# A two-layer hybrid trunk on eight cores: norm transposes and the convolution branch's transposes by DMA, folded weights kept in DRAM, first loads reordered

## What was changed

- The second norm of every pass, and the first norm of the passes of layer 1, are transposed by DMA from ScalarE's queue straight into hT; DVE makes the scaled tile hb, with the gain broadcast in gB, and GpSimd only the inverse root. The first norm of layer 0 stays on TensorE.
- cn is transposed by DMA into hT; SiLU then works in place there.
- The folded w_out of each layer is written to DRAM in the first sequence and read back in the second, without w_pw, w_pool and the fold.
- The conv_w load is split in two per quarter; x chunks 4 to 15 of the first sequence load from GpSimd's queue; at the start the bias loads come early, and w_pw, w_pool and w_out wait for the last pieces of pbuf.
- The first w_down chunk is loaded after the last transpose of the second norm.

```diff
+    wo_d = nc.dram_tensor("wo_scratch", [L, 128, 8 * D], BF16).ap()
...
+    gB = alloc("gB", [128, D], F32, rD(8192))
+    c = rD()
+    hb_more = [alloc("hbm%d" % i, [128, D], BF16, c) for i in range(4)]
...
     def hb_of(tag, tc):
+        if tag[0] == 2:
+            return (hb_main + hb_more)[tc % 8]
...
+    def by_dma(tag):
+        return tag[0] == 2 or tag[0] == 1 and tag[2] > 0
+
+    def hb_ring(tag):
+        return 8 if tag[0] == 2 else 4
+
     def hb_on_act(tag, tc):
-        return tc % 2 == 1 if tag[0] == 1 else tc % 4 == 3
+        return tc % 2 == 1
...
-            e.dma_start(out=wlF[32 * c4:32 * c4 + CW, :, :],
-                        in_=conv_w_d[:, :, c4 * NG:(c4 + 1) * NG].rearrange("l k g -> k l g")).then_inc(d_wl[i].sem, 16)
+            for k0, k1 in ((0, 16), (16, CW)):
+                e.dma_start(out=wlF[32 * c4 + k0:32 * c4 + k1, :, :],
+                            in_=conv_w_d[:, k0:k1, c4 * NG:(c4 + 1) * NG].rearrange("l k g -> k l g")).then_inc(
+                    d_wl[i].sem, 16)
+
+    def x_load(e, s, tc):
+        e.dma_start(out=x[:, tc, :], in_=x_d[s, tc * 128:(tc + 1) * 128, :]).then_inc((d_x if s else d_x0)[tc].up(s), 16)
...
-            e.wait_ge(dv_.sem, dv_.at("bank", "T", (1, s, l), tc))
+            if not by_dma((1, s, l)):
+                e.wait_ge(dv_.sem, dv_.at("bank", "T", (1, s, l), tc))
+            elif q == 0:
+                for i in range(tc, tc + 4):
+                    e.wait_ge(d_h[i % 8].sem, d_h[i % 8].at((1, s, l), i))
...
-        def ya_tr(s, l, j):
-            e.wait_ge(ac_.sem, ac_.at("cn", s, l, j, 3))
-            for c in range(3):
-                i = group("YA", s, l, j, c)
-                for q in range(4):
-                    ins = e.transpose(bankb[i][:, q * 128:(q + 1) * 128], cn[j % 2][:, q, c * 128:(c + 1) * 128],
-                                      identb[:])
-                ins.then_inc(pe_.up("YA", s, l, j, c), 1)
-
         def out_proj(s, l, tc):
...
                 if j == 0:
-                    e.wait_ge(ac_.sem, ac_.at("bank", "wc", s, l, 1, 1))
+                    if s == 0:
+                        e.wait_ge(ac_.sem, ac_.at("bank", "wc", s, l, 1, 1))
+                    else:
+                        e.wait_ge(d_wf[1].sem, d_wf[1].at(s, l))
...
-                        e.wait_ge(ac_.sem, ac_.at("bank", "YA", s, l, j, 2))
+                        e.wait_ge(ac_.sem, ac_.at("ya", s, l, j, 2))
...
-                e.wait_ge(dv_.sem, dv_.at("bank", "T", (2, s, l), 4 * j + 3))
+                for i in range(4 * j, 4 * j + 4):
+                    e.wait_ge(d_h[i % 8].sem, d_h[i % 8].at((2, s, l), i))
...
                 if tc == 14:
                     prep_s(s, l)
-                    if not late_fold(s, l):
+                    if s == 0 and not late_fold(s, l):
                         prep_w(s, l)
-            if not late_fold(s, l):
+            if s == 0 and not late_fold(s, l):
                 fold_w(s, l)
             for j in range(NJ):
...
-            ya_tr(s, l, 0)
             spatial(s, l, NJ - 1)
             t2 = (2, s, l)
             for tc in range(NTC):
                 out_proj(s, l, tc)
-                if tc % 4 == 2 and tc + 2 < NTC:
-                    ya_tr(s, l, tc // 4 + 1)
-                if tc >= 3:
-                    norm_tr(t2, tc - 3)
...
+        def hb_g(tag, tc):
+            if tc == 0:
+                e.wait_ge(d_g.sem, d_g.at(tag))
+            n = hb_ring(tag)
+            if tc >= n:
+                e.wait_ge(d_h[(tc - n) % 8].sem, d_h[(tc - n) % 8].at(tag, tc - n))
+            e.wait_ge(gp_.sem, gp_.at("rstd", tag, tc))
+            e.scalar_tensor_tensor(out=hb_of(tag, tc)[:], in0=x[:, tc, :], scalar=rsd[:, tag[0], tc:tc + 1], in1=gB[:],
+                                   op0=ALU.mult, op1=ALU.mult).then_inc(dv_.up("hb", tag, tc), 1)
...
-                if tc >= 3:
-                    norm_put(t2, tc - 3)
+                if tc >= 2:
+                    hb_g(t2, tc - 2)
+            hb_g(t2, 14)
+            hb_g(t2, 15)
...
+                        if l + 1 < L and slot >= 6:
+                            hb_g((1,) + nx, slot - 6)
...
+        def h_move(tag, tc):
+            j, q = tc // 4, tc % 4
+            e.wait_ge(dv_.sem, dv_.at("hb", tag, tc))
+            e.dma_start(out=hT[:, j, :, q * 128:(q + 1) * 128], in_=hb_of(tag, tc)[:], transpose=True).then_inc(
+                d_h[tc % 8].up(tag, tc), 16)
...
         def cn_apply(s, l, j):
             e.wait_ge(gp_.sem, gp_.at("lna", s, l, j))
-            if j >= 2:
-                e.wait_ge(pe_.sem, pe_.at("YA", s, l, j - 2, 2))
             for q in range(4):
                 e.activation(out=cn[j % 2][:, q, :], in_=ctk[j % 2][:, q, :], func=AF.Identity, scale=lna[:, q, 8:9],
                              bias=lna[:, q, 9:10]).then_inc(ac_.up("cn", s, l, j, q), 1)
+            for q in range(4):
+                e.wait_ge(ac_.sem, ac_.at("cn", s, l, j, q))
+                e.dma_start(out=hT[:, j, 0:3, q * 128:(q + 1) * 128], in_=cn[j % 2][:, q, :], transpose=True).then_inc(
+                    d_y[q].up(s, l, j), 16)
 
         def ya_put(s, l, j):
+            for q in range(4):
+                e.wait_ge(d_y[q].sem, d_y[q].at(s, l, j))
             for c in range(3):
-                e.wait_ge(pe_.sem, pe_.at("YA", s, l, j, c))
-                e.activation(out=hT[:, j, c, :], in_=bankb[BK("YA", s, l, j, c)][:, 0:NT], func=AF.Silu,
-                             scale=pvc(l, PV_LNG + c), bias=pvc(l, PV_LNB + c)).then_inc(
-                    BK.free("act", "YA", s, l, j, c), 1)
+                e.activation(out=hT[:, j, c, :], in_=hT[:, j, c, :], func=AF.Silu, scale=pvc(l, PV_LNG + c),
+                             bias=pvc(l, PV_LNB + c)).then_inc(ac_.up("ya", s, l, j, c), 1)
...
-                if tc > 0 and hb_on_act(t2, tc - 1):
-                    hb_act(t2, tc - 1)
+                if tc >= 3:
+                    h_move(t2, tc - 3)
                 if tc in (4, 8):
                     cn_apply(s, l, tc // 4 + 1)
                 if tc % 4 == 2 and tc + 2 < NTC:
                     ya_put(s, l, tc // 4 + 1)
-            hb_act(t2, 15)
+            for tc in range(13, NTC - 1):
+                h_move(t2, tc)
...
+                    if n == 1:
+                        h_move(t2, NTC - 1)
...
+                        if l + 1 < L and slot >= 7:
+                            h_move((1,) + nx, slot - 7)
...
+        def load_g(tag):
+            src = norm1_g_d if tag[0] == 1 else norm2_g_d
+            e.dma_start(out=gB[:], in_=src[tag[2]].partition_broadcast(128)).then_inc(d_g.up(tag), 16)
...
+        for tc in range(4, NTC):
+            x_load(e, 0, tc)
...
-                load_wout(s, l)
+                if s == 0:
+                    load_wout(s, l)
+                else:
+                    e.wait_ge(d_wf[0].sem, d_wf[0].at(0, l))
+                    e.dma_start(out=w_out[:].rearrange("p k n -> p (k n)"), in_=wo_d[l]).then_inc(d_wf[1].up(s, l), 16)
...
+                e.wait_ge(d_p[NJ - 1].sem, d_p[NJ - 1].at(s, l))
+                e.wait_ge(d_ph.sem, d_ph.at(s, l))
                 load_pw(s, l)
                 load_wout(s, l)
...
+            e.wait_ge(dv_.sem, dv_.at("yb", s, l, NJ - 1, 2))
+            t2 = (2, s, l)
+            load_g(t2)
             e.wait_ge(d_ct[0].sem, d_ct[0].at(s, l))
             e.wait_ge(d_ct[1].sem, d_ct[1].at(s, l))
             for fp in range(NRING):
                 load_ring(s, l, fp)
-            e.wait_ge(dv_.sem, dv_.at("yb", s, l, NJ - 1, 2))
-            load_wd(s, l, 0)
-            t2 = (2, s, l)
             for tc in range(NTC):
-                hb_scale(t2, tc)
+                rstd(t2, tc)
                 if tc in (2, 6):
                     ln_scale("lna", lna, s, l, tc // 4 + 2)
+            for tc in range(8, NTC):
+                e.wait_ge(d_h[tc % 8].sem, d_h[tc % 8].at(t2, tc))
+            load_wd(s, l, 0)
...
-            if j == 1:
+            if j == 1 and s == 0:
                 e.wait_ge(ac_.sem, ac_.at("bank", "wc", s, l, 1, 1))
+                e.dma_start(out=wo_d[l], in_=w_out[:].rearrange("p k n -> p (k n)")).then_inc(d_wf[0].up(s, l), 16)
...
-        for tc in range(12):
-            x_load(0, tc)
+        for tc in range(4):
+            x_load(e, 0, tc)
+        par_load(e, 1)
+        b_load(0, 0)
...
+            if pr is None:
+                y_move(s, l, 3)
```

More of the change, by code:

```diff
@@ L234, in build_pass @@
     d_x = [Count(nc, "dma_x%d" % i, values, 16) for i in range(NTC)]
+    d_x0 = [Count(nc, "dma_x_first%d" % i, values, 16) for i in range(NTC)]
     d_out = [Count(nc, "dma_out%d" % i, values, 16) for i in range(2)]
     d_par = [Count(nc, "dma_par%d" % l, values, 16 * 7) for l in range(L)]
-    d_wl = [Count(nc, "dma_wl%d" % i, values, 16 * 2) for i in range(2)]
+    d_wl = [Count(nc, "dma_wl%d" % i, values, 16 * 4) for i in range(2)]
     d_tw = [Count(nc, "dma_toewr%d" % i, values, 16) for i in range(2)]
```

(59 more changed lines are left out.)

## The computation

```python
# per core: x (2, 2048, 1024) float32; two layers; widths: conv 384, gating 384, pooling 256; D_FF 2816
for l in range(2):
    h = rms_norm(x, norm1_g[l])
    z = h @ w_in[l]                                   # 1792 columns: a, gate | u, v | pool
    y = a * sigmoid(gate)
    y = causal_depthwise_conv(y, conv_w[l], width=31) + conv_b[l]
    ya = silu(layer_norm(y, conv_ln_g[l], conv_ln_b[l])) @ w_pw[l]
    yb = u' * (tril(w_s[l]) applied over 128 positions to layer_norm(v') + b_s[l])   # u', v' = gelu(u, v)
    yc = ((trailing means over 2, 4, 8, 16 tokens - token) @ w_pool[l]) * pool_scale[l]
    x = x + concatenate([ya, yb, yc]) @ w_out[l]
    h = rms_norm(x, norm2_g[l])
    gate, up = split(h @ w_gate_up[l])
    x = x + (silu(gate) * up) @ w_down[l]
return rms_norm(x, final_g)
```

## Where the time went without the edit

| What | Value |
|---|---|
| time, median of 3 runs | 2785.76 us (2785.35 to 2802.95) |
| profiled execution | 2786.89 us, span of its slowest core 2785.3 us |
| spans of the eight cores | 2778.1 to 2785.3 us |
| TensorE matmul busy | 2702.5 us (97%), 14838 instructions |
| DVE, ScalarE, GpSimd busy | 1191.0 us (43%), 773.8 us (28%), 562.5 us (20%) |
| chain that ended last | TensorE 93%, DMA 2%, issue 1%, GpSimd 1% |
| DMA | 192.31 MB, mean 69 GB/s |
| granted TensorE clock, mean | 0.985 |

### One profiled run, no edit

The page is one execution under the profiler, slowest core; times in us unless marked ns, Lnnn a source line. Parts: engine busy times, 40 slices in busy tenths (PEclk is TensorE's granted clock), DMA queues, the critical chain, the costliest instruction groups (busy, mean ns, idle before and its releaser), DMA issues.

```text
span 2785.3 us, 41607 instructions; the slowest of 8 cores (2778.1 to 2785.3 us)
## 1 busy us (share of the span) xinstructions
PE 2702.5 (97%) x14838; PEld 1351.6 (49%) x14838; DVE 1191.0 (43%) x1935; ACT 773.8 (28%) x1298; POOL 562.5 (20%) x684
## 2 busy tenths in 40 slices
PE   5799999999999999999989999999999999999998
PEld 3465444444565544444446554444445654444443
DVE  4547331324536613233464752332344573323146
ACT  3435633011434510111253441011033362010103
POOL 5406200000511700000152260000023152000001
PEclk9889999999999999999999999999999999999999
DMA  6937435220053652321373564222103371232202
GB/s 168 196 92 127 88 65 91 39 31 16 9 106 78 98 72 38 46 38 16 106 188 85 101 85 60 39 31 38 16 16 58 101 117 17 31 53 34 36 16 121
DMA packets 232571, 192.31 MB, mean 69 GB/s; under 512 B 79736, under 2 KB 189876, under 8 KB 232116
## 3 DMA queue, kind: packets, MB, share of 16 engines
q0 software_dynamic: 129984, 94.91, 24.2%
q1 hardware_dynamic: 99066, 88.39, 11.5%
q10 hardware_dynamic: 3322, 6.35, 0.7%
HBM read 233.89 MB, written 30.93 MB: 95 GB/s over the span
## 4 chain that ended last, share of the span: by engine, by line
PE 93%; DMA 2%; issue 1%; POOL 1%; SPq 1%; ACT 1%; DVE 0%; ACTq 0%; POOLq 0%; DVEq 0%
PE bank L327 77%; PE bank L474 7%; PE bank L337 2%; PE bank L398 2%; PE bank L419 2%; PE bank L418 2%; SPq L299 1%; DMA wlF<-conv_w 1%; POOL hb L1138 1%; DMA pbuf<-yst 1%; DMA out<-ost 0%; PE bank L458 0%; POOL rsd L1120 0%; PE bank L509 0%; ACT hb L877 0%
## 5 line engine op out<-in xcount | busy, mean ns | idle before, releaser
L327 PE MATMUL bank<-hT,ring 128*128 128x512 bf16 x5632 | 1226.7, 379 | 0.0
L327 PEld LDWEIGHTS bank<-hT,ring 128*128 128x128 bf16 x5632 | 549.7, 98 | 656.4
L832 DVE TENSOR_TENSOR act<-t,bank 128x512 bf16<-128x512 f32 x352 | 241.9, 687 | 930.4 <-PE bank L327 902.2
L327 PE MATMUL bank<-wd,act 128*128 128x512 bf16 x2816 | 621.0, 380 | 3.3 <-DVE act L832 3.3
L707 DVE TENSOR_TENSOR x_sb<-x_sb,bank 128x512 f32<-128x512 f32 x640 | 437.0, 686 | 320.9 <-PE bank L327 251.2
L1094 ACT ACTIVATE t<-bank 128x512 f32<-128x512 f32 x352 | 209.3, 595 | 1299.5 <-PE bank L327 1299.3
L327 PEld LDWEIGHTS bank<-wd,act 128*128 128x128 bf16 x2816 | 276.0, 98 | 337.3 <-issue 7.4
L1180 POOL DMA_DIRECT2D ring<-w_gate_up x88 | 77.5, 891 | 813.0 <-PE bank L327 811.5
L474 PE MATMUL bank<-w_out_sb,hT 128*128 128x512 bf16 x1024 | 230.2, 379 | 0.0
L1138 POOL TENSOR_SCALAR hb<-x_sb,rsd 128x1024 bf16<-128x1024 f32 x70 | 203.7, 2909 | 12.3 <-POOL rsd L1120 11.3
L327 PE MATMUL bank<-w_ag,hT 128*128 128x384 bf16 x1024 | 180.9, 335 | 0.1
(11 more groups left out here) (129 smaller groups left out, 1557.2 us busy)
## 6 DMA issues: line engine op xcount, KB each, us to landing
ring<-w_gate_up POOLq DMA_DIRECT2D x88, 512.0 KB, 7.7
toe<-toe_scratch SPq DMA_DIRECT2D x96, 256.0 KB, 2.8
wd<-w_down POOLq DMA_DIRECT2D x12, 1536.0 KB, 12.4
x_sb<-x SPq DMA_DIRECT2D x32, 512.0 KB, 12.0
out<-ost SPq DMA_DIRECT2D x32, 512.0 KB, 2.8
w_ag<-w_in POOLq DMA_DIRECT2D x4, 1536.0 KB, 24.0
w_uvz<-w_in POOLq DMA_DIRECT2D x8, 768.0 KB, 16.3
toe_scratch<-stg ACTq DMA_DIRECT2D x4, 1536.0 KB, 10.3
```

The source lines that it names most:

```text
L327: ins = e.matmul(out, a, b, start=(n == 0), stop=(n == len(pairs) - 1))
L832: e.tensor_tensor(out=act[:, f - f0, j * NT:(j + 1) * NT], in0=tt_[n % 2][:], in1=bank[BK("up", s, l, f, j)][:], op=ALU.mult).then_inc(BK. ...
```

## Measured

The kernel now needs 0.93% more time.

| | before | after |
|---|---|---|
| time, median of 10 runs | 2790.56 us (lowest 2785.35) | 2819.63 us (lowest 2809.91) |
| TensorE busy | 2702.5 us | 2668.0 us |
| span less TensorE busy | 82.8 us | 144.2 us |
| granted TensorE clock, mean of the slowest core | 0.985 | 0.971 |

The changed kernel takes 1.0093 times the time of before, 95% interval 1.0063 to 1.0123: slower, outside the range of the prediction. In one of the ten runs before and three of the ten after, cores ran at a lower clock (up to 3256 us): the medians above include these runs, the ratio leaves them out, and without them the medians are 2790.3 and 2815.6 us.

The account below looks back on a forecast made before the run. TensorE, busy 2702.5 of 2785.3 us, was taken to bound the kernel: 2785 - 87 (work removed) - 15 (start waits) + 20 (new waits) = 2703 us. It predicted 2705 us, range 2665 to 2785.

Parts of the forecast that it names:

- TensorE's time is what counts: Whole kernel: TensorE, busy 2702.5 of 2785.3 us, bounds it, so only TensorE time removed and its new waits count.
- 87 us removed from TensorE: Norm transposes, cn transposes and the second sequence's fold: 60, 15 and 12 us leave TensorE, at 78 ns per transpose.
- 15 us at the start: Kernel start: splitting the conv_w load and putting the last pbuf pieces ahead of other loads gives back about 15 us.
- 20 us (5 in each pass): Output projection: new TensorE waits at the stage's end, before gate_up, and for the convolution branch's ya add 20 us.
- The norm transposes keep up at 3.6 us per tile: Output-projection stages: if a DMA transpose keeps up with 3.6 us per tile, TensorE waits only at the stage's end.
- The way to the other side: Output-projection stages: transposes holding queue or ScalarE 6 us end each some 40 us late, about 2845 us; slower by over 1%: 0.13.

## Looking back

### Why the prediction was wrong

The forecast was a gain, to 2705 us; measured was a loss of 0.93%. The main cause: the convolution branch's transposes by DMA. With that branch alone put back on TensorE the changed kernel takes 2769.7 us (ratio 0.9919) instead of 2819.6 us (1.0093), and with that branch alone moved to DMA the kernel before takes 2864.6 us (1.026). Taken apart in this order, the three parts of the change sum to the loss:

| part | worth | from |
|---|---|---|
| convolution branch by DMA, on top of the rest | +49 us, give or take 10 | 1.0093 less 0.9919 |
| norm transposes by DMA, with that branch on TensorE | 0, give or take 8 | 0.9919 with them, 0.9917 without |
| folded weights in DRAM and first loads reordered, alone | -23 us, give or take 6 | 0.9917 |

The parts are not independent: the branch alone costs the kernel before 72 us, not 49.

- **TensorE's time is what counts: right.** It was busy 97% before, and every part of the outcome is read as TensorE's busy time, its waits and its clock.
- **87 us removed from TensorE (60 for norm transposes, 15 for the branch's, 12 for the fold): too much.** The step priced a 128x128 transpose at its group's busy time divided by its count, 78 ns. What one transpose adds is less: an output-projection stage of before took 63.1 us with no idle time, its 256 matmuls at 3.45 us per 16 are 55.2 us, and the 140 transposes between them are the other 7.9 us, 56 ns each. At that price the norm gives 43 us, cn 11 us and the fold 11 us: an estimate of 65 us. The price of the matmuls is from the chain of the kernel before:

```profile
254.07 3.45 PE bank L474 x16
```

- **15 us at the start: too much, in size only.** The first matmuls of ag begin 7 us earlier (33.6 for 40.3 us). The wait for pbuf's pieces fell from 13.5 to 5.3 us, but new waits at the same place took back 5.2 us. The first output projection begins 9 us earlier (216.2 for 225.4 us). With the fold's 11 us that is 20 of the 23 us that these two parts gained alone.
- **20 us (5 in each pass) for waits at the stage's end and for the convolution branch: this is the step that failed.** At the end of the output projection TensorE did not wait for a norm transpose at all. Within it, it waited 64.7 us, in 14 waits, for the convolution branch, where 20 us had been counted for both. There the next four tiles' cn (the branch's normalised tiles) must be scaled, transposed and put through SiLU within the 14 us of four output tiles. On the chain of the last pass it took 16.6 us, of which 9.2 us were the last transpose's landing. With the first 3 MB of w_gate_up loads moved away the wait was 27.5 us and the longest landing 6.7 us instead of 12.3 us. The two kinds of transposes also hold each other up: the longest wait, 19.0 us in the first pass, began with a norm transpose whose issue kept ScalarE for 8.8 us, so that cn came 7.9 us late, and its landing then took 9.7 us. The forecast looked at the rate at which tiles follow and not at the latency of this loop. The Trainium skill, DMA: Bandwidth & Descriptors, Rules for kernel authors, says of transfers from SP, ACT and GpSimd that they "all run on the same 16 DMA engines and interleave"; the shorter landing with the loads moved away agrees.
- **The clock was not in the sum.** The granted clock of the four output-projection stages was 1.00 before and 0.83, 0.87, 0.89 and 0.91 after. Weighted by the stages' lengths that is about 39 us of full-speed time not granted, or some 79 us at 1.2 instead of 2.4 GHz, part of them while TensorE waited anyway. The same 1024 matmuls took 247.8 us, where four times 55.2 us are 221: 27 us more. In the last pass the clock was full until TensorE waited 3.9 us, ahead of 2290.28, and 8.8 us, ahead of 2314.36; it was lower in the work behind each wait, and full again from 2327 us on, after TensorE had worked without a pause since 2314 (start and end us, length; busy us of TensorE, its weight loads, DVE, ScalarE, GpSimd; granted clock, DMA share, GB/s):

```profile
2270.50:2281.00 10.50, 9.88 (x46) 4.35 (x46) 9.72 (x22) 5.24 (x9) 4.34 (x6) 1.00 0.46 80
...
2290.00:2300.00 10.00, 9.72 (x39) 4.18 (x40) 5.48 (x7) 4.82 (x9) 1.58 (x4) 0.85 1.46 179
...
2314.00:2327.00 13.00, 12.63 (x46) 5.07 (x47) 5.91 (x8) 4.91 (x9) 1.57 (x4) 0.76 0.33 82
2327.00:2333.00 6.00, 4.25 (x20) 1.77 (x19) 4.18 (x5) 4.66 (x8) 1.58 (x4) 1.00 0.76 153
```

  With 41 us of extra matmuls put into these waits the stages took 4 us less, at 0.91 to 0.94, so here an idle microsecond cost more than itself; the whole kernel did not get faster by it. Over the whole, TensorE's busy time fell by 34.5 us, where the 65 us of removed work should have come off: the missing 30 us are slower matmuls, by this estimate 27 of them in these four stages. Its idle time outside these 64.7 us fell by only 3 us (79.5 for 82.8).
- **The norm transposes keep up at 3.6 us per tile: right, and still worth nothing.** An issue takes 1.2 us and a tile lands in 2.8 us (medians), but their queue is ScalarE's. Some issues beside weight loads last longer, and ScalarE's next instruction waits for them. ScalarE's timeline in layer 1 of the first sequence:

```profile
767.66 10.26 ACTq L933 DMA_TRANSPOSE hT<-hb  x1
778.08 0.87 ACT L943 ACTIVATE sg<-bank 128x384 f32<-128x384 f32 x2 [9.99 <-issue]
```

  The sigmoid waited 10 us, and DVE and TensorE behind it. With the convolution branch on TensorE, moving the norm transposes to DMA leaves TensorE busy 30 us less and idle 34 us more; 19.9 us of that are waits for SiLU's output, which stands behind the norm transposes in ScalarE's program, and 10 us are waits for what follows the sigmoid (13.1 for 2.9 us). This is argued from the two traces; no run took the long issues away.
- **The way to the other side** that the forecast named, a transpose that holds its queue or ScalarE for 6 us each time, did not happen: 1.2 us is the rule and 10 us the exception. The loss came mainly from latency in one dependent loop.

### What to carry to other kernels

Moving work off the bounding engine pays only if the way round is shorter than the time at which its result is needed: sum the latency of the dependent loop (scale, issue of each transfer, landing beside the loads that really run then, last step) and hold it against the window, and don't stop at the rate. Price removed instructions by what a stage without them would take, not by a group's busy time over its count. Where the bounding engine has been free of idle time, add the clock to the price of every wait that comes in.

### What the runs showed of the hardware

- A DMA transpose occupied ScalarE's queue for about 1.2 us at both sizes used: 1.20 us (median) for 96 KB and 1.23 us for 256 KB, and up to 10.3 us for one that ran beside weight loads. Four small ones cost nearly four large ones.
- The transposes move in small packets: packets under 512 B rose from 79736 to 207248, for 31.5 MB more, some 250 B each. Their queue's share rose from 0.7% to 6.8% of the 16 engines' time; 6.1% of 2812 us is 172 us, so an estimate of 184 GB/s when they run. The plain transfers of SyncE's queue moved 86.29 MB in 11.0%, by the same estimate about 279 GB/s. Both are rough: packet times overlap where the transposes run beside loads (the DMA share of 1.46 above is more than the whole). The Trainium skill, Advanced Engine Details and Errata, X-Bar Transpose (TRN2), says that transposes are as fast as regular DMAs; by this estimate they were slower here, and the measurement decides.
- Time from issue to landing beside 3 MB of loads: 3.3 us median and 12.3 us at most for a cn transpose; 2.6 and 6.7 us with the loads moved away.
